# Pool-state load moved ahead, one counter per output store, and final-norm products of three prompt tiles on GpSimd

### What is the reference?

```python
def rmsnorm(x, g):
    y = x * rsqrt(mean(x * x, axis=-1) + EPS)
    return y * g

def layer(x, mem_k, mem_v, conv_prev, pool_prev, pos, ...):
    h = rmsnorm(x, norm_g)
    hc, bc, cc, gc, hp, gp, q, ga, mc, mp, ma = split(h @ w_in, idx)
    u_ext = concatenate([conv_prev, cc * hc], axis=1)
    conv_br = (bc * causal_conv3(u_ext) * silu(gc)) @ w_br_conv
    p_ext = concatenate([pool_prev, hp], axis=1)
    mixed = causal_multiscale_pool(p_ext, pos)
    pool_br = (einsum(mixed, pool_w) * pool_scale * silu(gp)) @ w_br_pool
    att_br = (attention(q, mem_k, mem_v) * silu(ga)) @ w_br_att
    merged = sigmoid(mc) * conv_br + sigmoid(mp) * pool_br + sigmoid(ma) * att_br
    return x + merged @ w_out, u_ext[:, -2:], p_ext[:, -15:]

for l in range(2):
    xp, ... = layer(xp, k_p, v_p, zeros, zeros, pos_p, ...)
    xs, ... = layer(xs, cache_mem_k[l], cache_mem_v[l], state_conv[l], state_pool[l], pos_s, ...)
y_prompt, y_sample = rmsnorm(xp, final_norm_g), rmsnorm(xs, final_norm_g)
```

### What does the change do?

The load of the samples' pooling state becomes a step of its own ("stp"): group 0 is issued in the convolution after j = 3, each next group behind the product of the one before. The output stores get a counter each and no longer wait for one another, and the store of the pool state's old part is put at the start of the convolution. The final-norm products of P0 and P1 of the first half and of P0 of the second half go to GpSimd, as two operations a chunk; P0's at the end are done in two parts of four chunks, one step later. The stores of y at the end get their own counters, and P1b's products come after the samples' sum. ScalarE waits only for products into h (`into_h`) before a square or a norm. ScalarE runs one small activation at the start. In the background queue, the first K piece after the last V piece of a head waits for one more prompt tile.

```diff
-        if background and not (background[0][0] == "T" and gap[0] < 1):
+        if background and not (background[0][0] in "TB" and gap[0] < 1):
             what, piece = background.pop(0)
-            if what == "X":
+            if what in "XE":
                 gap[0] = 0
...
-            background.append(("U", lambda v=v: unit(v)))
+            kind = {("V", 3): "E", ("K", 0): "B"}.get(order[v][1:], "U")
+            background.append((kind, lambda v=v: unit(v)))
...
     def nmul(t, l, x_of, final=False, lo=0, hi=KC):
         a = sum_of[t.col]
-        st = P.add("nmul", dve=hi - lo, t=t, l=l, x_of=x_of, final=final, of=a, lo=lo, hi=hi)
+        e = "pool" if final and t in (P0, P1) else "dve"
+        st = P.add("nmul", t=t, l=l, x_of=x_of, final=final, of=a, lo=lo, hi=hi, by=e, **{e: 2 * (hi - lo) if e == "pool" else hi - lo})
...
     def store_y(t, half, fins):
-        P.add("yst", t=t, half=half, fins=fins, done=P.dma_done("x%d" % t.col, 2))
+        key = ("y%d" if half else "x%d") % t.col
+        P.add("yst", t=t, half=half, fins=fins, key=key, done=P.dma_done(key, 2))
...
-        if prev and j == (7 if t is S0 else 1):
+        if prev and j == (7 if t is S0 else 2):
             nsum(prev, "aA%d" % (prev.col // 512))
-        if prev and j == (7 if t is S0 else 3):
-            fin = nmul(prev, None, outs[prev.col], True)
-            store_y(prev, 1, [fin] * 2)
+        if prev and t is not S0 and j in (3, 6):
+            fins[j] = nmul(prev, None, outs[prev.col], True, 0 if j == 3 else 4, 4 if j == 3 else 8)
+            if j == 6:
+                store_y(prev, 1, [fins[3], fins[6]])
         if t is S0 and j == 7:
             nsum(S0, "S")
+            store_y(P1b, 1, [nmul(P1b, None, outs[768], True)] * 2)
             store_y(S0, 1, [nmul(S0, None, outs[1024], True)] * 2)
...
+        def pool_state(g):
+
+            st = P.add("stp", l=l, g=g, done=P.dma_done("pst", 2))
+            for q in range(2):
+                P.take(st, "e%d" % q, POOL_SE[q])
...
         if sample:
             P.add("stc", l=l, done=P.dma_done("ucS"))
+            P.add("str", l=l, src="st_p", after=None, done=P.dma_done("out_st_p%d" % l))
...
             free(w, st)
+            if sample and j == 3:
+                pool_state(0)
...
         if sample:
-            P.add("str", l=l, src="cvSo", after=("conv", "pool"), done=P.dma_done("state"))
-            P.add("str", l=l, src="st_p", after=None, done=P.dma_done("state"))
+            P.add("str", l=l, src="cvSo", after=("conv", "pool"), done=P.dma_done("out_cvSo%d" % l))
...
+            if t.kind == "S" and g < 3:
+                pool_state(g + 1)
...
+        def into_h(st):
+
+            return [s.end("dve") for s in of["nmul"] if s.no < st.no and not s.f["final"]][-1] if st.no > of["nmul"][0].no else 0
...
+            w.wait_ge(dsem["vt"], 16)
+            a.activation(out=tmp15[:, 0, 0:1], in_=vt[:, 0:1], func=AF.Square).then_inc(warm, 1)
...
                     w.wait_ge(sem[("nsum", "pe")], at["pe"] + 1)
-                    w.wait_ge(sem[("nmul", "dve")], ended("nmul", "dve", st))
+                    w.wait_ge(sem[("nmul", "dve")], into_h(st))
...
                     own("nmul", ended("nmul", "dve", st))
+                    w.wait_ge(sem[("nmul", "pool")], ended("nmul", "pool", st))
                     w.wait_ge(sem[("conv", "act")], at["act"] + 1)
...
+                elif k == "nmul" and f["by"] == "pool":
+                    t = f["t"]
+                    w.wait_ge(sem[("nsum", "act")], f["of"].end("act"))
+                    w.wait_ge(dsem["vt"], 16)
+                    for c in range(f["lo"], f["hi"]):
+                        x_ready(w, f["x_of"], t, c)
+                        xv = x_src(f["x_of"], t, c)
+                        g.tensor_tensor(out=xv, in0=xv, in1=rs_of(f["of"]), op=ALU.mult).then_inc(mine, 1)
+                    for c in range(f["lo"], f["hi"]):
+                        xv = x_src(f["x_of"], t, c)
+                        w.wait_ge(mine, at["pool"] + c - f["lo"] + 1)
+                        g.tensor_scalar(out=xv, in0=xv, scalar1=vcol(V_FG, c), scalar2=None, op0=ALU.mult).then_inc(mine, 1)
...
-                elif k == "poolA" and f["done"]:
+                elif k == "stp":
                     w.wait_ge(dsem["pst"], f["done"] - 32)
...
-                    w.wait_ge(dsem["state"], f["done"] - 16)
...
-                    i.then_inc(dsem["state"], 16)
+                    i.then_inc(dsem["out_%s%d" % (src, l)], 16)
```

More of the change, by code:

```diff
@@ L198, in nmul @@
         a = sum_of[t.col]
-        st = P.add("nmul", dve=hi - lo, t=t, l=l, x_of=x_of, final=final, of=a, lo=lo, hi=hi)
+        e = "pool" if final and t in (P0, P1) else "dve"
+        st = P.add("nmul", t=t, l=l, x_of=x_of, final=final, of=a, lo=lo, hi=hi, by=e, **{e: 2 * (hi - lo) if e == "pool" else hi - lo})
         if a.buf and hi == KC:
-            P.let_go(a.buf["rs"], ("nmul", "dve", st.end("dve")))
+            P.let_go(a.buf["rs"], ("nmul", e, st.end(e)))
         return st
     def store_y(t, half, fins):
-        P.add("yst", t=t, half=half, fins=fins, done=P.dma_done("x%d" % t.col, 2))
+        key = ("y%d" if half else "x%d") % t.col
+        P.add("yst", t=t, half=half, fins=fins, key=key, done=P.dma_done(key, 2))
     def mem_norm():
@@ L267, in last_out @@
             nsq(t, outs[t.col], "S" if t is S0 else "aA%d" % (t.col // 512))
-        if prev and j == (7 if t is S0 else 1):
+        if prev and j == (7 if t is S0 else 2):
             nsum(prev, "aA%d" % (prev.col // 512))
-        if prev and j == (7 if t is S0 else 3):
-            fin = nmul(prev, None, outs[prev.col], True)
-            store_y(prev, 1, [fin] * 2)
+        if prev and t is not S0 and j in (3, 6):
+            fins[j] = nmul(prev, None, outs[prev.col], True, 0 if j == 3 else 4, 4 if j == 3 else 8)
+            if j == 6:
+                store_y(prev, 1, [fins[3], fins[6]])
         if t is S0 and j == 7:
             nsum(S0, "S")
+            store_y(P1b, 1, [nmul(P1b, None, outs[768], True)] * 2)
             store_y(S0, 1, [nmul(S0, None, outs[1024], True)] * 2)
+    fins = {}
     late = []
@@ L375, in make_plan @@
         if sample:
-            P.add("str", l=l, src="cvSo", after=("conv", "pool"), done=P.dma_done("state"))
-            P.add("str", l=l, src="st_p", after=None, done=P.dma_done("state"))
+            P.add("str", l=l, src="cvSo", after=("conv", "pool"), done=P.dma_done("out_cvSo%d" % l))
         if half:
-            P.add("str", l=l, src="uH", after=("conv", "pool"), done=P.dma_done("state"))
+            P.add("str", l=l, src="uH", after=("conv", "pool"), done=P.dma_done("out_uH%d" % l))
         items = [(g, t) for g in range(4) for t in ([P0, S0, P1] if sample else [P0, P1])]
@@ L403, in make_plan @@
             a = P.add("poolA", banks=4, pe=4, act=4, dve=2 * (sums + 1 + (2 if at0 else 0)), pool=2 if t.kind == "S" else 4,
-                      l=l, g=g, t=t, w=w, at0=at0, done=P.dma_done("pst", 2) if t.kind == "S" else None)
+                      l=l, g=g, t=t, w=w, at0=at0)
+            if t.kind == "S":
+                a.f["state"] = P.by_kind["stp"][-1]
             p = no % 2
             for q in range(2):
-                P.take(a, "e%d" % q, POOL_E[p][q] if t.kind == "P" else POOL_SE[q])
-                if t.kind == "P":
+                if t.kind == "S":
+                    a.buf["e%d" % q] = POOL_SE[q]
+                else:
+                    P.take(a, "e%d" % q, POOL_E[p][q])
                     P.let_go(POOL_E[p][q], ("poolA", "dve", a.end("dve")), ("poolA", "pool", a.end("pool")))
@@ L421, in make_plan @@
         if sample:
-            P.add("str", l=l, src="hpSo", after=("poolA", "pool"), done=P.dma_done("state"))
+            P.add("str", l=l, src="hpSo", after=("poolA", "pool"), done=P.dma_done("out_hpSo%d" % l))
         if half:
-            P.add("str", l=l, src="hpH", after=("poolA", "pool"), done=P.dma_done("state"))
+            P.add("str", l=l, src="hpH", after=("poolA", "pool"), done=P.dma_done("out_hpH%d" % l))
         tiles = ([S0] if sample else []) + [P0, P1]
@@ L585, in build_program @@
         consts = es.enter_context(nc.semaphore("consts_dve"))
+        warm = es.enter_context(nc.semaphore("warm_act"))
         def wgt(i, kc):
@@ L955, in _ @@
                         if q < 2:
-                            e = vacant(w, st, "e%d" % q)
+                            if t.kind == "S":
+                                for kind, e_, value in f["state"].was["e%d" % q]:
+                                    w.wait_ge(sem[(kind, e_)], value)
+                                e = slots[st.buf["e%d" % q]]
+                            else:
+                                e = vacant(w, st, "e%d" % q)
                             a.activation(out=e[:, at_:at_ + n], in_=bk(st, q)[:, 0:n], func=AF.Copy).then_inc(mine, 1)
@@ L1003, in _ @@
             w.wait_ge(dsem["vt"], 16)
+            w.wait_ge(warm, 1)
```

(17 more changed lines are left out.)

### What did one profiled run look like?

One profiled execution on the slowest core, in us unless ns is written; L12 is line 12 of the kernel. 1 busy time (PEld: TensorE's weight loads), 2 busy tenths in 40 slices (PEclk: granted clock), 3 DMA queues, 4 the chain that ended last, 5 costly groups with the idle time before them and its releaser, 6 DMA issues.

```text
span 2002.6 us, 35405 instructions; the slowest of 8 cores (1990.1 to 2002.6 us)
## 1 busy us (share of the span) xinstructions
PE 1906.6 (95%) x11838; PEld 949.4 (47%) x12040; DVE 1011.4 (51%) x1877; ACT 609.0 (30%) x1277; POOL 383.4 (19%) x900
## 2 busy tenths in 40 slices
PE   6999999999999999999898988999999999799996
PEld 2555544444444444444444544444545555344444
DVE  4556564334565573334565546533355565563335
ACT  3454232112551231112652223211145322221113
POOL 1122322111012222111012322211111222321100
PEclk9999999999999999999999998999999999899999
DMA  8767957554445557558788886644455687764422
GB/s 185 119 111 110 151 75 106 80 77 67 60 64 72 69 71 98 80 77 152 114 183 156 143 139 110 99 75 74 74 85 98 103 145 132 140 102 68 72 43 90
DMA packets 112462, 203.67 MB, mean 102 GB/s; under 512 B 17184, under 2 KB 28192, under 8 KB 112160
## 3 DMA queue, kind: packets, MB, share of 16 engines
q0 software_dynamic: 85248, 169.91, 57.1%
q1 hardware_dynamic: 27040, 31.49, 5.7%
HBM read 357.45 MB, written 15.21 MB: 186 GB/s over the span
## 4 chain that ended last, share of the span: by engine, by line
PE 83%; DMA 7%; DVE 4%; issue 3%; ACT 2%; DVEq 0%; POOL 0%; SPq 0%; ACTq 0%; POOLq 0%
PE bank L698 54%; PE bank L689 27%; DMA o_pls<-st_p 2%; DMA aC<-x_p 2%; DMA y_p<-xT 1%; PE bank L709 1%; DVE hT L1030 1%; DVE xT L1030 1%; DMA ucS<-st_c 1%; DMA o_cvs<-cvSo 1%; PE bank L797 1%; DMA scr<-st_p 1%; PE bank L840 1%; DVE scr L1104 1%; ACT aA L906 0%
## 5 line engine op out<-in xcount | busy, mean ns | idle before, releaser
L698 PE MATMUL bank<-hT,wring 128*128 128x512 bf16 (+1 forms) x6855 | 1302.9, 342 | 20.3 <-ACT qsbS L925 4.1
L698 PEld LDWEIGHTS bank<-hT,wring 128*128 128x128 bf16 x7008 | 591.5, 98 | 660.0 <-issue 24.8
L1214 POOL DMA_DIRECT2D wring<-w_in x352 | 187.9, 543 | 783.8 <-PE bank L689 521.4
L990 ACT ACTIVATE scr<-bank 128x512 f32<-128x512 f32 (+1 forms) x240 | 125.2, 522 | 547.8 <-PE bank L698 547.7
L1182 DVE TENSOR_TENSOR scr<-bank,scr 128x512 f32<-128x512 f32 x160 | 95.6, 598 | 277.2 <-PE bank L689 277.2
L689 PE MATMUL bank<-mgR,wring 128*128 128x512 bf16 (+2 forms) x823 | 131.4, 317 | 4.0 <-DVE xT L1195 3.5
L689 PE MATMUL bank<-aP,wring 128*128 128x512 bf16 (+1 forms) x626 | 125.7, 341 | 3.5 <-DVE aP L1137 2.8
L689 PE MATMUL bank<-aC,wring 128*128 128x512 bf16 (+1 forms) x632 | 126.5, 341 | 1.3 <-DVE aP L1137 0.9
L689 PE MATMUL bank<-aA,wring 128*128 128x512 bf16 (+1 forms) x627 | 126.1, 341 | 0.7
L1180 DVE TENSOR_TENSOR scr<-bank,scr 128x512 f32<-128x512 f32 (+1 forms) x80 | 47.8, 597 | 152.9 <-PE bank L689 145.4
L689 PEld LDWEIGHTS bank<-mgR,wring 128*128 128x128 bf16 x832 | 72.8, 98 | 61.1 <-issue 3.7
(11 more groups left out here) (130 smaller groups left out, 1601.9 us busy)
## 6 DMA issues: line engine op xcount, KB each, us to landing
wring<-w_in POOLq DMA_DIRECT2D x352, 256.0 KB, 6.8
mgR<-ck POOLq DMA_DIRECT2D x32, 512.0 KB, 8.4
mgR<-cv POOLq DMA_DIRECT2D x32, 512.0 KB, 8.4
wring<-w_kv POOLq DMA_DIRECT2D x32, 256.0 KB, 12.2
wring<-w_bc POOLq DMA_DIRECT2D x32, 256.0 KB, 5.4
wring<-w_bp POOLq DMA_DIRECT2D x32, 256.0 KB, 5.7
wring<-w_ba POOLq DMA_DIRECT2D x32, 256.0 KB, 5.5
wring<-w_o POOLq DMA_DIRECT2D x32, 256.0 KB, 4.5
```

Of the source, the lines that this page charges most:

```text
L698: ins_ = pe.matmul(out, wgt(block_no, kc), hT[:, kc, t.col:t.col + t.n], start=(kc == 0), stop=(kc == KC - 1))
L990: a.activation(out=sg[:, 0:n], in_=bk(st, 0)[:, 0:n], func=AF.Sigmoid).then_inc(mine, 1)
L1214: g.dma_start(out=wring[:, issued % RING, 0:src.shape[1]], in_=src).then_inc(dsem["W%d" % (issued % RING)], 16)
```

### What were the times without the change?

| | |
|---|---|
| time, median of 3 runs | 2002.27 us (2001.44 to 2003.14) |
| the profiled execution's own time | 2004.39 us |
| its span on the slowest core (core 2) | 2002.6 us |
| spans of the eight cores | 1990.1 to 2002.6 us |
| mean granted TensorE clock of the cores | 0.983 to 0.988 |
| busy, share of the span: TensorE / VectorE / ScalarE / GpSimd | 95% / 51% / 30% / 19% |
| chain that ended last: TensorE / DMA / VectorE / issue | 83% / 7% / 4% / 3% |

### Faster or slower?

The edit hardly moved the run time (-0.23%).

The changed kernel takes 1998.47 us (median of 20 runs) against 2003.04 us for the kernel before beside it: a ratio of 0.9977, 95% interval 0.997 to 0.9985. It is faster, by 4.6 us, where 26 were forecast.

The account below looks back on a forecast made before the run. TensorE, busy 95% of the span, was taken to set the time, so its waits and the end after its last product count. Sum: 2002.3 - 23.8 - 4 + 4 - 2 = 1976.5 us, predicted 1976 us, range 1966 to 1988 us.

Parts of the forecast that it names:

- at the end, with eight products fewer on VectorE, the end gains about 4 us: End of the kernel: the store's own counter removes TensorE's 3.3 us wait; with fewer VectorE products, about 4 us gained.
- GpSimd takes three times as long, 8 us for four chunks: Final-norm products: GpSimd's time for four chunks, estimated at 8 us from VectorE's 2.66 us.
- I charge 4 us of TensorE waiting there: Start of the second half's first layer: GpSimd's last half tile is stored 5 us later, costing 4 us of TensorE waiting.
- nearly all of 23.8 us back: First pooled sample tile of each second-half layer: loading the pooling state during the convolution removes nearly all 23.8 us waited.
- VectorE, freed of four such groups in the attention stage: Attention stage: VectorE's relief from four product groups, with the later start of the next head's scores, gives about 2 us.
- the later start of the next head's scores: Attention stage: together with VectorE's relief from four product groups, gives back about 2 us.

### Why was the prediction wrong?

**The main cause.** GpSimd's products cost about 23 us: with the same change, but all final-norm products on VectorE, the kernel took 1975.1 us in place of 1998.5 us. The forecast charged them 4 us in all. 10.2 us are lost at the end of the kernel (1988.3 us with only the last tile back on VectorE), and the other 13.2 us come back when the first half's two tiles go back to VectorE as well; on the mean of the cores 10.5 us of that is TensorE's idle time from 955 to 1100 us, at the start of the third block (19.8 against 9.3 us). Without its charge for GpSimd the sum would have been 1972.5 us, near the 1975.1 us; that is in part luck, since no run takes its other terms one by one and one gain, named below, stands in none of them.

**The step "at the end, with eight products fewer on VectorE, the end gains about 4 us"** failed: it counted what VectorE is spared and not who now waits for GpSimd. TensorE's last product did come 16 us earlier on the slowest core, at 1976.8 in place of 1992.9 us. But the time from there to the end grew from 10.0 to 22.1 us on the mean of the cores. GpSimd worked on the last tile from 1962.9 to 1986.7 us, and SyncE issues stores in a fixed order: the second half of that tile stands ahead of all stores of the tiles behind it, which VectorE had finished by 1985.2 us. So 3,328 KB (1,024 of this half tile, 2,048 of the two later tiles, 256 of the samples) left together after 1986.8 us and took about 10 us at 350 GB/s. That the order is what costs most is shown by a run with GpSimd kept and only that one store moved to the end of the queue: it took 1990.9 us, 7.6 us less. The gain from the stores' own counters is real: the wait of 3.3 us for the residual sum fell to 1.1 us, and to 0.3 us with the products on VectorE.

**The step "GpSimd takes three times as long, 8 us for four chunks"** (a chunk is 128 of the 1024 channels) was too low; it takes 11.5 to 12.1 us (four first operations of 1.30 to 1.44 us, four second ones of 1.59 us on the mean), over four times VectorE's 2.7 us. The estimate was also used only for the start of the block and not for the end.

**The step "I charge 4 us of TensorE waiting there"** (at the start of the third block, where the last products, the store of y and the conv state's load follow one another) mis-sized the term: 13.2 us. The chain was read rightly, but three things were not priced. First, the conv state's load took 21.6 us in place of 12.4: it left 2.8 us earlier than in the kernel before and still landed 6.4 us later, and TensorE waited 9.8 us for it. Second, GpSimd is itself in the convolution's path: it makes a copy of two columns for every tile and issues the weights, in one order with the products. With the conv state loaded early, so that the chain through the stores is cut, GpSimd still cost 7 to 10.5 us against the same kernel with VectorE's products, and the trace shows VectorE standing 3.0 us for the products and 4.2 us for that copy; TensorE then waits 2.7 us (3.3 us in the changed kernel). Third, a wait costs TensorE more than itself: behind the waits of 3.3 and 9.8 us the first products took 0.44 us each on the slowest core, where they take 0.22 us at the full clock. The mean granted clock from 955 to 1100 us was 0.93 on the eight cores of the changed kernel and 0.98 with the products on VectorE.

**The step "nearly all of 23.8 us back"** held in the main: the wait for the first pooled sample tile fell to 8.9 us on the slowest core of the changed kernel and to 3.4 us with VectorE's products; on the mean of the cores TensorE's idle time in these two stretches fell by 16.4 us. What remains stands behind the next groups' state loads, two of which stand on the chain of the changed kernel with over 11 us each. No run takes this part of the change alone.

**The step "VectorE, freed of four such groups in the attention stage", for a part of 2 us,** failed: VectorE was not relieved. From 955 to 1045 us it was busy 57.2 us in the changed kernel and 57.5 us with all products on VectorE (slowest cores). It was spared sixteen products of 0.68 us, but 28 operations of the attention there took 857 ns each beside GpSimd, 349 ns without it: 14.3 us more. The other part, the later start of the next head's scores, was not taken alone: TensorE's waits for ScalarE's exponentials fell from 1.7 us to between 0.2 and 1.3 us over the cores, and to 0.6 to 0.8 us with the products on VectorE. A gain that the sum does not have is larger. In the kernel before TensorE waited 4.1 us on every core for a copy of the samples' queries by ScalarE (line 925), which stood behind squares that waited for VectorE's final-norm products. This wait is 0.8 us in the changed kernel, and 0.8 us too with the products on VectorE. It fits the change by which ScalarE waits only for products into h; no run takes that alone either.

**What stays open.** On the mean of the eight cores GpSimd's products at the start of the third block cost 15.0 us with the conv state's load in its old place and 7.3 us with the early load, so about half runs through the stores and that load; the 7.3 us rest on two times of one of the kernels. Why the load took 21.6 us in place of 12.4 is not shown. The DMA engines were busier around it (0.96 against 0.85 of the stretch from 1050 to 1100 us), but the 704 KB copy issued just behind it, which I had suspected, is not the main cause: with the copy moved back the load took 19.4 us and the kernel 1997.8 us.

### What carries over to other kernels?

Before work is given to an idle engine, ask what that engine does in order behind it, and which in-order queue waits for its result: a slow producer near the end should have its store issued last, not in program order. Price a wait of TensorE with the slow products that follow it. When a change bundles a gain and a relief, run it once without the relief: here that alone showed 23 us. And look whether the relieved engine was relieved: beside GpSimd, VectorE lost what it had been spared.

### What did the runs show of the hardware?

GpSimd at 128x512 in single precision, from the groups of GpSimd's instructions of the changed kernel, 955 to 1045 us (last columns: busy us, mean ns):

```profile
L1270 POOL TENSOR_SCALAR xT<-xT,vt 128x512 f32<-128x512 f32 x16 | 25.2, 1587 | 0.0
L1266 POOL TENSOR_TENSOR xT<-xT,aP 128x512 f32<-128x512 f32 x8 | 11.3, 1444 | 0.0
L1266 POOL TENSOR_TENSOR xT<-xT,aC 128x512 f32<-128x512 f32 x8 | 10.0, 1297 | 11.2 <-ACT aC L944 11.2
```

The product with a column of scalars takes longer than the product of two tiles. The Trainium skill ("GPSIMD Engine Reference", section 4.1) puts two-input operations at about twice VectorE's time and one-input ones at roughly line rate. The first agrees: 1.30 to 1.44 us against 0.69 us for VectorE's product of two tiles in SBUF (line 1222). The second does not, if the product with a column counts as one input: 1.59 us against 0.49 us for the same operation on VectorE (line 1101), and the measurement decides. GpSimd's times are those beside a busy VectorE; no run has it alone.

VectorE slows down beside GpSimd: eight products of 128x256, both inputs in SBUF, took 5.76 us while GpSimd ran its products, and 3.25 us with GpSimd idle. The attention's products with a column of scalars slow down more. The same line of the program from 955 to 1045 us, first in the changed kernel, then with all products on VectorE:

```profile
L1195 DVE TENSOR_SCALAR scr<-scr,stP 128x256 bf16<-128x256 f32 x28 | 22.3, 857 | 1.2 <-DVE stP L1189 1.1
```

```profile
L1194 DVE TENSOR_SCALAR scr<-scr,stP 128x256 bf16<-128x256 f32 x28 | 8.0, 349 | 1.2 <-DVE stP L1188 1.1
```
